# Expert order on chip by token count, with a smaller token budget for three of the eight experts

### What does this kernel compute?

```python
def swiglu(x, w_gate, w_up, w_down):
    return (jax.nn.silu(x @ w_gate) * (x @ w_up)) @ w_down

def moe_swiglu(x, w_router, e_gate, e_up, e_down):
    B, S, D = x.shape                     # 1, 256, 1024
    t = x.reshape(B * S, D)
    logits = (t @ w_router).astype(jnp.float32)
    top_val, top_idx = lax.top_k(logits, TOP_K)          # TOP_K = 2
    top_w = jax.nn.softmax(top_val, axis=-1)
    gates = jnp.sum(jax.nn.one_hot(top_idx, N_EXPERTS, dtype=jnp.float32) * top_w[..., None], axis=1)
    out = jnp.zeros_like(t)
    for e in range(N_EXPERTS):            # 8 experts, hidden width 3584
        out = out + gates[:, e:e + 1] * swiglu(t, e_gate[e], e_up[e], e_down[e])
    return out.reshape(B, S, D)
```

### Which lines change?

The router now also sorts experts 1 to 7 by their number of tokens. The work goes by places: place 0 stays with expert 0, and the three experts with the fewest tokens take places 1, 4 and 6 (`LEAN`). In a lean place only the group of 64 slots is computed: no up or down product for the group of 32, no silu or product of its hidden rows, one turn fewer, and the scatter reads 64 rows. The gates and the slots are rearranged into the order of places by VectorE, and SyncE reads the expert's number of a place into a register with which it addresses the weights of places 1 to 7. The flag for further passes is now also set when fewer than three of experts 1 to 7 have 64 tokens or fewer.

```diff
+LEAN = (1, 4, 6)
+RANK_AT = [0] + [1 + (LEAN.index(e) if e in LEAN else len(LEAN) + [i for i in range(1, N_EXP) if i not in LEAN].index(e))
+                 for e in range(1, N_EXP)]
...
+    def expert_part(self, w, q, row, cols):
+        i, p = q // NQ, self.p
+        if i % N_EXP == 0:
+            return w[0][0][row:row + 256, cols].rearrange("(k p) n -> p k n", p=P)
+        if i not in self.expert:
+            self.expert[i] = p.nc.values_load(
+                p.order[0:1, i % N_EXP:i % N_EXP + 1], engines=[mybir.EngineType.SP], min_val=1, max_val=N_EXP - 1,
+                skip_runtime_bounds_check_because="a permutation of the experts behind the first")
+        return w[0, bass.ds(self.expert[i], 1), row:row + 256, cols].rearrange("o (k p) n -> p (o k) n", p=P)
...
-                p.nc.sync.dma_start(views[view], src).then_inc(*to.step((name, view)))
+                p.nc.sync.dma_start(views[view], src() if name[0] == p.moe else src).then_inc(*to.step((name, view)))
...
 def pe_pair_up(p, st, q, *key):
...
-    mm.then_inc(*p.t.step(key or ("pair_up", q)))
+        made = [("used", (st, "up", q, kq))] if q // NQ in p.lean else []
+        if kq == 3:
+            made.append(key or ("pair_up", q))
+        if made:
+            mm.then_inc(*p.t.step(*made))
...
 def pe_experts(p, st, count, begun=False):
...
         if q:
-            pe_pair_down(p, st, q - 1)
+            pe_pair_down(p, st, q - 1, frees=(q - 1) // NQ in p.lean)
         if c == 2 and e:
             p.pe.wait_ge(*p.v.at("added", e - 1, 1, 1))
-        pe_four_up(p, st, q)
-        if q:
+        if e not in p.lean:
+            pe_four_up(p, st, q)
+        if q and (q - 1) // NQ not in p.lean:
             pe_four_down(p, st, q - 1)
         pe_expert_turn(p, q)
...
 def dve_router(p, st):
...
+    nc.vector.scalar_tensor_tensor(out=p.overflow[:, :], in0=few, scalar=float(len(LEAN)), in1=many, op0=ALU.is_lt,
+                                   op1=ALU.max).then_inc(*p.v.step(("flag",)))
...
+    nc.vector.tensor_tensor(same, other, own, ALU.is_equal).then_inc(*p.v.step(("same_count",)))
+    nc.vector.tensor_tensor(sooner, other, own, ALU.is_lt).then_inc(*p.v.step(("lower_count",)))
...
+    nc.vector.tensor_reduce(before, sooner, AX.X, ALU.add).then_inc(*p.v.step(("count_rank",)))
...
+    nc.vector.tensor_copy(p.order[:, :], number).then_inc(*p.v.step(("order",)))
+    chosen_by = place_of.unsqueeze(1).to_broadcast([P, TT, E, E])
+    for what, by_expert, made in (("gates", logit, p.gates[:, :, :]), ("sorted", place, p.place[:, 0, :, :])):
+        nc.vector.tensor_tensor(by_place, chosen_by, by_expert.unsqueeze(2).to_broadcast([P, TT, E, E]), ALU.mult).then_inc(
+            *p.v.step((what, "by_place")))
+        dve.wait_ge(*p.v.at(what, "by_place"))
+        nc.vector.tensor_reduce(made, by_place, AX.X, ALU.add).then_inc(*p.v.step((what,)))
+        dve.wait_ge(*p.v.at(what))
...
 def experts_again(p, st):
...
     for q in queues:
         q.wait_ge(*p.v.at("flag"))
+    p.sp.wait_ge(*p.v.at("order"))
```

More of the change, by code:

```diff
@@ L89, in build_constants @@
     add("earlier_expert", np.tile((e[None, :] < e[:, None]).astype(np.float32).reshape(1, -1), (P, 1)))
+    add("rank_at", np.tile(RANK_AT, (P, 1)))
     return np.concatenate(cols, axis=1)
@@ L163, in __init__ @@
         self.stored = self.steps("stores", 16)
+        self.lean = LEAN
         self.place_memory()
@@ L240, in place_memory @@
         self.spans = put_between("chunk_spans", [P, 2, 6])
+        self.order = put_between("expert_at", [P, N_EXP], mybir.dt.int32)
         silu_at = at[0]
@@ L372, in plan_slots @@
             self.first_loads[st] = self.ring.names[n:]
+        self.moe = [st for st, stage in enumerate(self.stages) if stage[0] == "moe"][0]
         self.ring.place([st for st, stage in enumerate(self.stages) if stage[0] in ("gla", "ab", "c", "mem")],
@@ L406, in __init__ @@
         self.turned = {}
+        self.expert = {}
     def add(self, name, load, turned=False):
@@ L449, in up @@
         def up(q):
-            e, col = q // NQ % N_EXP, q % NQ * FE
+            cols = slice(q % NQ * FE, (q % NQ + 1) * FE)
             for kq in range(4):
                 self.add((st, "up", q, kq),
-                         [(part, w[0][e][kq * 256:(kq + 1) * 256, col:col + FE].rearrange("(k p) n -> p k n", p=P))
+                         [(part, lambda w=w, row=kq * 256: self.expert_part(w, q, row, cols))
                           for part, w in (("wide_gate", a["exp_w_gate"]), ("wide_up", a["exp_w_up"]))])
@@ L461, in expert_chunks @@
             for d in range(2):
-                row = q % NQ * FE + d * 256
                 self.add((st, "down", q, d),
-                         [("rows", a["exp_w_down"][0][q // NQ % N_EXP][row:row + 256, 0:D].rearrange("(j p) n -> p j n", p=P))])
+                         [("rows", lambda q=q, d=d: self.expert_part(a["exp_w_down"], q, q % NQ * FE + d * 256, slice(0, D)))])
         for q in range(last + 2):
@@ L1360, in pe_gather_two, with full_before, up_made, down_made @@
     mm.then_inc(*p.t.step(("gathered", first, part)))
+def full_before(p, q):
+    return next((i for i in range(q - 1, -1, -1) if i // NQ not in p.lean), None)
+def up_made(p, q):
+    return p.t.at("pair_up" if q // NQ in p.lean else "four_up", q)
+def down_made(p, q):
+    return p.t.at("pair_down" if q // NQ in p.lean else "four_down", q)
+def filled(p, e):
+    return PAIR if e in p.lean else SLOTS
 def pe_pair_up(p, st, q, *key):
@@ L1398, in pe_expert_turn @@
     pe.wait_ge(*p.v.at("pair_h", q))
-    pe.wait_ge(*p.v.at("four_h", q))
+    lean = q // NQ in p.lean
+    if not lean:
+        pe.wait_ge(*p.v.at("four_h", q))
     if q:
         pe.wait_ge(*p.s.at("hT", q - 1))
-    for j in range(3):
+    for j in range(2 if lean else 3):
         src = p.h[0][:, j * P:(j + 1) * P] if j < 2 else p.h[1][:, 0:P]
@@ L1433, in pe_four_down @@
     if c == 0 and e:
-        p.pe.wait_ge(*p.s.at("y_four", e - 1, 1))
-        p.pe.wait_ge(*p.v.at("y_four", e - 1))
+        was = full_before(p, e * NQ) // NQ
+        p.pe.wait_ge(*p.s.at("y_four", was, 1))
+        p.pe.wait_ge(*p.v.at("y_four", was))
     for d in range(2):
@@ L1463, in pe_scatter @@
 def pe_scatter(p, e, count):
-    pe, nc = p.pe, p.nc
+    pe, nc, n = p.pe, p.nc, filled(p, e)
     pe.wait_ge(*p.s.at("pickT", e))
@@ L1473, in pe_scatter @@
             b, cols = SCATTER_BANK[tt, half], slice(half * 512, (half + 1) * 512)
-            nc.tensor.matmul(p.bank[b][:, :], p.pickT[0:SLOTS, tt, :], p.y_hi[:, cols], start=True, stop=False, skip_group_check=True)
-            mm = nc.tensor.matmul(p.bank[b][:, :], p.pickT[0:SLOTS, tt, :], p.y_lo[:, cols], start=False, stop=True,
+            nc.tensor.matmul(p.bank[b][:, :], p.pickT[0:n, tt, :], p.y_hi[0:n, cols], start=True, stop=False, skip_group_check=True)
+            mm = nc.tensor.matmul(p.bank[b][:, :], p.pickT[0:n, tt, :], p.y_lo[0:n, cols], start=False, stop=True,
                                   skip_group_check=True)
@@ L1480, in pe_scatter_last @@
 def pe_scatter_last(p, e):
-    pe, nc = p.pe, p.nc
+    pe, nc, n = p.pe, p.nc, filled(p, e)
     pe.wait_ge(*p.s.at("pickT", e))
-    pe.wait_ge(*p.s.at("y_four", e, 1))
-    pe.wait_ge(*p.v.at("y_four", e))
+    if e not in p.lean:
+        pe.wait_ge(*p.s.at("y_four", e, 1))
+        pe.wait_ge(*p.v.at("y_four", e))
     pe.wait_ge(*p.s.at("y_pair", e))
@@ L1490, in pe_scatter_last @@
                 pe.wait_ge(*p.v.at("y_pair", e))
-            nc.tensor.matmul(p.bank[SCATTER_BANK[tt, half]][:, :], p.pickT[0:SLOTS, tt, :].bitcast(F32),
-                             p.y[:, half * 512:(half + 1) * 512], start=True, stop=True, skip_group_check=True).then_inc(
+            nc.tensor.matmul(p.bank[SCATTER_BANK[tt, half]][:, :], p.pickT[0:n, tt, :].bitcast(F32),
+                             p.y[0:n, half * 512:(half + 1) * 512], start=True, stop=True, skip_group_check=True).then_inc(
                 *p.t.step(("scattered", e, half, tt)))
@@ L1518, in pe_experts @@
             pe_gather(p, *group)
-    pe_four_down(p, st, last, frees=False)
+    if count - 1 not in p.lean:
+        pe_four_down(p, st, last, frees=False)
     pe_pair_down(p, st, last, frees=True)
@@ L1911, in act_expert_rows @@
         if e >= 3:
-            p.act.wait_ge(*p.t.at("four_up", (e - 2) * NQ - 1))
+            p.act.wait_ge(*up_made(p, (e - 2) * NQ - 1))
     if len(group) == 1:
@@ L1938, in y_four @@
     def y_four(e):
+        if e in p.lean:
+            return
         act.wait_ge(*p.t.at("four_down", e * NQ + NQ - 1))
@@ L1945, in y_high @@
             act.wait_ge(*p.t.at("scattered", e - 1, 1, 1))
+        n = filled(p, e)
         for half in range(2):
@@ L1948, in y_high @@
             made = (p.s, (("y_pair", e), ("y_four", e, 1))) if half == 0 else (p.v, (("y_pair", e), ("y_four", e)))
-            for key in made[1]:
+            for key in made[1][:1] if e in p.lean else made[1]:
```

(82 more changed lines are left out.)

### What does the profiler show before the change?

How to read it: one execution, slowest core, us unless ns; L and a number is a source line. 1 busy time by engine, 2 the same in 40 slices (tenths; PEclk the granted TensorE clock), 3 DMA queues, 4 the chain that set the end, 5 groups by cost and what they waited for, 6 DMA issues and landing times.

```text
span 2530.3 us, 40505 instructions
## 1 busy us (share of the span) xinstructions
PE 2502.2 (99%) x18081; PEld 1775.1 (70%) x18081; DVE 1052.5 (42%) x1486; ACT 819.4 (32%) x1134; POOL 142.8 (6%) x144
## 2 busy tenths in 40 slices
PE   9999999999999999999999999999999999999998
PEld 7899885444444444444446997798998998889897
DVE  6755562010101010000115557846556555766554
ACT  5444342110101011010113443744443443644442
POOL 2200130000000000000000001000000002500000
PEclk9999999999999999999999999999999999999999
DMA  7665468999999999999995645246656656365651
GB/s 275 197 226 188 160 217 331 370 361 386 381 354 373 389 379 352 378 388 376 367 336 191 199 168 181 102 169 211 198 188 200 199 167 226 108 212 180 219 185 53
DMA packets 335238, 641.51 MB, mean 254 GB/s; under 512 B 15700, under 2 KB 128512, under 8 KB 334672
## 3 DMA queue, kind: packets, MB, share of 16 engines
q1 hardware_dynamic: 330208, 618.64, 68.7%
q0 software_dynamic: 4848, 20.20, 2.4%
HBM read 637.72 MB, written 1.05 MB: 252 GB/s over the span
## 4 chain that ended last, share of the span: by engine, by line
PE 93%; DVE 4%; ACT 1%; DMA 1%; issue 0%; SPq 0%; POOL 0%; DVEq 0%
PE bank L620 17%; PE bank L622 17%; PE bank L621 17%; PE bank L1372 16%; PE bank L1386 8%; PE bank L1419 8%; PE bank L1441 4%; DVE part_lo L568 1%; PE bank L1056 1%; PE bank L1027 1%; PE bank L1404 1%; DMA turned_raw<-in_w_in_dram 1%; PE bank L632 1%; PE bank L1040 1%; PE bank L1358 1%
## 5 line engine op out<-in xcount | busy, mean ns | idle before, releaser
L568 DVE TENSOR_TENSOR part_lo<-raw,part_hi 128x2048 fp32r<-128x2048 f32 x149 | 339.1, 2291 | 160.0 <-ACT part_hi L560 160.0
L620 PE MATMUL bank<-x_hi,turned_part_hi 128*128 128x256 f32 x1440 | 401.9, 279 | 0.0
L621 PE MATMUL bank<-x_lo,turned_part_hi 128*128 128x256 f32 x1440 | 399.0, 277 | 0.0
L622 PE MATMUL bank<-x_hi,turned_part_lo 128*128 128x256 f32 x1440 | 399.0, 277 | 0.0
L560 ACT ACTIVATE part_hi<-raw 128x2048 fp32r<-128x2048 f32 x149 | 281.4, 1908 | 16.8 <-DMA raw<-in_mem_w_kv_dram 10.0
L620 PEld LDWEIGHTS bank<-x_hi,turned_part_hi 128*128 128x128 f32 x1440 | 270.8, 188 | 6.3 <-issue 3.0
L621 PEld LDWEIGHTS bank<-x_lo,turned_part_hi 128*128 128x128 f32 x1440 | 271.0, 188 | 3.2
L622 PEld LDWEIGHTS bank<-x_hi,turned_part_lo 128*128 128x128 f32 x1440 | 270.7, 188 | 0.0
L568 DVE TENSOR_TENSOR turned_part_lo<-turned_raw,turned_part_hi 128x2048 fp32r<-128x2048 f32 x98 | 223.8, 2315 | 89.0 <-ACT turned_part_hi L560 87.9
L2599 DVE TENSOR_TENSOR h<-silu,bank 128x256 f32<-128x256 f32 x56 | 23.6, 421 | 458.2 <-ACT silu L1958 458.2
L1372 PE MATMUL bank<-raw,expert_in 128*64 128x512 f32 x896 | 214.1, 598 | 0.0
(11 more groups left out here) (274 smaller groups left out, 3484.9 us busy)
## 6 DMA issues: line engine op xcount, KB each, us to landing
raw<-in_exp_w_gate_dram SPq DMA_DIRECT2D x112, 512.0 KB, 6.5
raw<-in_exp_w_up_dram SPq DMA_DIRECT2D x112, 512.0 KB, 7.8
raw_hi<-in_exp_w_gate_dram SPq DMA_DIRECT2D x112, 512.0 KB, 8.2
raw_hi<-in_exp_w_up_dram SPq DMA_DIRECT2D x112, 512.0 KB, 9.5
raw<-in_exp_w_down_dram SPq DMA_DIRECT2D x56, 1024.0 KB, 12.7
raw_hi<-in_exp_w_down_dram SPq DMA_DIRECT2D x56, 1024.0 KB, 14.3
raw<-in_ffn_w_down_dram SPq DMA_DIRECT2D x55, 1024.0 KB, 5.0
turned_raw<-in_ffn_w_gate_dram SPq DMA_DIRECT2D x70, 512.0 KB, 4.2
```

Source lines behind the costliest of these rows:

```text
L568: p.nc.vector.tensor_tensor(p.part_lo[t][i][:, :], p.raw[t][i][:, :], p.part_hi[t][i][:, :].bitcast(F32), ALU.subtract).then_inc(*self.spl ...
L620: nc.tensor.matmul(out, stat_hi, move_hi, start=start, stop=False, skip_group_check=True)
L621: nc.tensor.matmul(out, stat_hi, move_lo, start=False, stop=False, skip_group_check=True)
L622: return nc.tensor.matmul(out, stat_lo, move_hi, start=False, stop=stop, skip_group_check=True)
```

### What were the times without the change?

| what | value |
|---|---|
| median of 3 runs | 2531.57 us (2531.26 to 2532.41) |
| span of the profiled execution | 2530.3 us |
| TensorE busy | 2502.2 us, 99% |
| VectorE busy | 1052.5 us, 42% |
| ScalarE busy | 819.4 us, 32% |
| HBM read | 637.72 MB, 252 GB/s over the span |
| first product of the experts | 399.69 us after the start of the span |
| last pair's down product of the experts | 1344.71 us |

### Faster or slower?

New time over old: 0.9851, so faster.

The changed kernel takes 2494.97 us (median of 4 runs, 2494.35 to 2496.88), beside 2531.99 us of the kernel before on the same chip: 37.0 us less, a ratio of 0.9851 with a 95% interval of 0.9837 to 0.9865. The prediction was 2490 us with a range of 2472 to 2513.

A forecast was written before the change was run, and what follows sets the result against it. It took lean places to become bound by weight loads at 387 GB/s, so the experts' stage ends at 1309 instead of 1352 us, 43 us less; with 2 us left for the sort it predicted 2490 us, range 2472 to 2513.

The forecast's parts named there:

- TensorE just ahead of memory: Experts' stage: TensorE sets the end only just; a 16.25 us step needs 387 GB/s, the best slice moved 389.
- The work removed: Lean steps of the experts: about 5.5 us less TensorE work in each of 21, or 116 us, only partly kept.
- The rate of the loads: Experts' weight loads: lean places become bound by them, at 387 GB/s against today's mean of 373.
- 333.4 MB at 387 GB/s are 861 us: Experts' weights beyond the 18.9 MB already in the ring: they flow from about 431 us and are in at 1292.
- the sum: Experts' stage: loads in at 431 + 861 = 1292 us, first places add about 4, the end about 13: 1309 us.
- The end of the stage: Last full step, its down product and wait for next stage's weights: about 13 us, ending at 1309 instead of 1352.
- two side figures: Gain left at other load rates in the experts' stage: 27 us at 380 GB/s, about 58 us at 395.
- The sort: On VectorE, about twenty tiny operations beside the first products: 2 us left on the path.
- The strongest way to the other side: Lean-place gaps drop TensorE's clock to 1.2 GHz, full places run partly at half speed: about 2570 us; slower, chance 0.10.

### Why was the prediction right, and where two of its terms were off?

**The main cause.** Lean places take TensorE's work away but no bytes. Leaving out the products of the 32 extra slots in three places is worth 109.2 us, measured with half of the weight bytes of those places left unloaded (2423.4 us against 2532.6 us). With all the bytes loaded, the kernel gained 37.0 us, as the loads of the experts' weights then set the pace at 393 to 394 GB/s. The 72 us that are missing have two parts. 15.3 us went into one pause at the end of the stage (2479.7 us with the next stage's rounding moved out of the way). The other 56.3 us, 2479.7 less 2423.4, are what moving all the bytes costs against half of them. In the traces of these two runs 36.4 us of the 56.3 stand as idle time of TensorE between 480 and 1260 us (41.0 against 4.6 us), and about 5 us at the end of the stage; the rest is not seen as idle time, which may be because a product counts as busy up to its modelled end. The cross-check: with the extra slots dropped from all eight experts, 35 more steps of less work, the kernel still took 2465.8 us, at the same 394 GB/s.

**TensorE just ahead of memory: right.** The prediction started from a step of 16.25 us that reads 6.29 MB, 387 GB/s, with the DMA share near 1. That the room is small showed at once: SyncE's waits for a free slot fell from 472.9 us to 23.8 us between 480 and 1260 us.

**The work removed: right, a little high.** It said 5.5 us for each of 21 steps, 116 us. A step with nothing to wait for fell from 16.25 to 10.82 us, 5.43 us, or 114 us for 21. With half the bytes the kernel gained 109.2 us; 2.4 us of what is missing are three new short waits of TensorE, 0.8 us each, for the first hidden values of the extra slots behind a lean place, and the rest is open.

**The rate of the loads: too low.** The term "333.4 MB at 387 GB/s are 861 us" took the need of one of TensorE's steps, which the best slice of the kernel before (389 GB/s) came out at too, for the rate that the loads can reach. That slice was still paced by TensorE. The queue that nearly always has a load waiting moves 394 GB/s, which makes 846 us, 15 us less. The trace bears it out: the last expert load landed at 1278 us, 18 us before the 1292 + 4 = 1296 us of the sum. The Trainium skill states, in "HBM Reference", section "Specifications (TRN2)", that a core streaming alone goes well above its share of the two cores' bandwidth of about 358 GB/s, to about 425; this trace, of one core alone, agrees that 358 is no limit here and shows 394.

**The end of the stage: too short.** The prediction put 13 us on the last full step, its down product and the wait for the next stage's weights, and had the stage end at 1309 us instead of 1352. It ended 36.2 us earlier than before, thus at about 1316, 38 us after the last expert load had landed. What it missed is not a wait of the next stage's products for their weights, but the place of ScalarE's roundings of those weights: they stand in ScalarE's in-order program before a silu that the experts need. Before, the first block had landed by the time ScalarE came to it; with loads as the limit it was there 22.6 us after ScalarE had become free for it, and TensorE stood still for 19.7 us. Moving them a step later brought 15.3 us.

**The size of the forecast: partly luck.** The last load came 18 us sooner than in the sum and the end took 25 us longer than its 13, and these two errors largely cancel, which is why 2490 was close to 2495. With only the rate corrected the sum gives 2475 us, with only the end corrected 2515, just outside the range. Of its two side figures, the 27 us of gain at 380 GB/s leave out the 2 us for the sort, while the 58 at 395 take them off.

**The sort: right to leave it nearly out.** It gave 2 us; with the sort, the reordering and the register addresses alone the kernel took 2533.0 us against 2532.6 us, a ratio of 1.0001 (0.9991 to 1.001). VectorE does it between 398.97 and 402.12 us, and the first hidden values are due at 408.45 us.

**The strongest way to the other side: it exists, but not in the full places.** The prediction feared that gaps would halve TensorE's clock for part of the full places. Through 120 us stretches with 12.8 and 21.4 us of idle time, in gaps of at most 1.6 us, the granted clock stayed at 1.00; with all places lean and over 22 us idle in 120 it did too. In the changed kernel it fell to 0.50, from 2.4 to 1.2 GHz, only in the pause of 19.7 us, and cost 2.4 us there (9.46 instead of 7.02 us for one up product). Shorter waits can do it as well. With the rounding moved, TensorE stood idle for 3.2 us before the last scatter, the clock was at 0.66 over the 5 us from 1295, and the scatter's products took 5.37 instead of 3.67 us. In that run, and in the one with all places lean, the clock was also at 0.57 over the 4 us from 412, behind an idle time of 2.3 us in the stage's first step; the kernel before and the changed kernel have the same idle time there and stayed at 1.00. The Trainium skill, "TensorE: Matmul & The Clock Gate", section "What's actually happening", states these two clocks and that the gate follows how busy the engine has been; the trace agrees with its two levels.

### What carries over to other kernels?

When an engine is 99% busy but the loads beside it run close to their best rate, work taken from the engine alone is kept only as far as the buffers and the remaining rate go: divide the bytes of a step by its new duration before counting the engine's saving, and measure the saving once with the bytes cut to see the two apart. When a stage changes from engine-bound to load-bound, what was prefetched early can land late: look for waits on the next stage's data that stand in an in-order engine program before work that the present stage still needs. Fewer bytes would now be worth more here than any further cut in TensorE's work: taking the extra slots from the other five experts as well brought 29 us, loading half the bytes of the three lean places 72 us.

### What did the runs show of the hardware that I had not expected?

The rate with a queue that nearly always has a load waiting was very even, 393 to 394 GB/s in eleven slices in a row with loads of 512 KB and 1 MB, at a DMA share shown as 1.04; so a share of 0.98 to 1.02 was not yet the top. SyncE shows the limit in its own issue times as well. Between 640 and 1260 us the middle one of its issues of 512 KB took 0.47 us in the kernel before, and 1.1 us (gate weights) and 1.2 us (up weights) in the changed one. Single issues tell less: one of 2.5 us stands already at 391.95 us, ahead of the stage, as in the kernel before (2.55 us at 391.33). From the changed kernel:

```profile
391.95 2.51 SPq L569 DMA_DIRECT2D raw<-in_exp_w_up_dram  x1
...
411.00 0.38 SPq L569 DMA_DIRECT2D raw<-in_exp_w_gate_dram  x1
411.43 0.56 SPq L569 DMA_DIRECT2D raw<-in_exp_w_up_dram  x1
...
1243.14 0.37 SPq L569 DMA_DIRECT2D raw<-in_exp_w_gate_dram  x1
1243.60 2.48 SPq L569 DMA_DIRECT2D raw<-in_exp_w_up_dram  x1
```

The issuing itself is hardly the limit: with half of the bytes in the lean places, and as many loads a step, the middle one of all expert loads issued between 600 and 1262 us took 0.38 us.

Loads whose HBM address comes from a register ran at the same rate as those with a fixed one: 382 and 365 GB/s in the run with the order alone, against 382 and 364 before, stretch for stretch.
